# Two experts' overflow in one further pass, and a row normalisation of two VectorE instructions

## What was changed

Ranks over 96 now stand in blocks of 64 columns. Two blocks, of any two experts, share one pass (columns 0 to 63 and 64 to 127). The first such pair is a regular thirteenth pass (`NQ = NP + 1`): it always runs, its experts' weights are loaded by the regular list (as experts 16 and 17, whose true numbers SyncE reads from SBUF), and its gather is issued ahead like the others. Only blocks beyond the first two run in a loop after it. For each block the router's table has seven blocks per expert (`XL`) in place of four; rank r over 96 stands in block (r - 96) // 64 of its expert, in column (r - 96) mod 64 and again 64 columns higher, so that a block can serve as either half of a pass. The list of blocks is built in four parts behind the first four passes. In `RowNorm` the shift, ScalarE's step, the gain and GpSimd's offset go; VectorE computes `(h - mean) * gain` and, after the power, `h * rstd + offset`.

```diff
-MAX_EXTRA = 10
+XCAP = 64
+XL = -(-(TOK - CAP) // XCAP)
+MAX_EXTRA = 14
+NX = MAX_EXTRA // 2
...
         dve.tensor_scalar(s[0:R, t, 13:14], s[0:R, t, 13:14], EPS, None, ALU.add).then_inc(self.var, 1)
-        if t:
-            self.gain(dve, t - 1)
+        h, mean, rstd = self.k.h[0:R, t], s[0:R, t, 12:13], s[0:R, t, 14:15]
+        if t == 0:
+            dve.wait_ge(self.gb_in, 32)
+        ch.link(dve.scalar_tensor_tensor(out=h, in0=h, scalar=mean, in1=self.gb[0:R, 0], op0=ALU.subtract, op1=ALU.mult))
         dve.wait_ge(self.rstd, t + 1)
-        dve.scalar_tensor_tensor(out=s[0:R, t, 15:16], in0=s[0:R, t, 12:13], scalar=-1.0, in1=s[0:R, t, 14:15],
-                                 op0=ALU.mult, op1=ALU.mult).then_inc(self.shift, 1)
+        dve.scalar_tensor_tensor(out=h, in0=h, scalar=rstd, in1=self.gb[0:R, 1], op0=ALU.mult, op1=ALU.add
+                                 ).then_inc(self.done, 1)
...
-        L(tt(slot, rank, base, ALU.add))
+        tt(slot, rank, base, ALU.add)
+        L(tt(base_cap, rank, base_cap, ALU.subtract))
...
-        L(tt(self.valr[:, :, NP:].rearrange("p n (r e) -> p n r e", e=NE), val.unsqueeze(2).to_broadcast([P, 2 * NT, 4, NE]),
-             parts[:, :, 0:4].unsqueeze(3).to_broadcast([P, 2 * NT, 4, NE]), ALU.mult))
...
+        L(dve.scalar_tensor_tensor(out=within, in0=within, scalar=1.0, in1=slot, op0=ALU.add, op1=ALU.mult))
+        L(dve.tensor_scalar(slot, within, 0.5, None, ALU.mult))
+        tt(self.valr[:, :, NP:].rearrange("p n (r e) -> p n r e", e=NE), val.unsqueeze(2).to_broadcast([P, 2 * NT, XL, NE]),
+           parts[:, :, 0:XL].unsqueeze(3).to_broadcast([P, 2 * NT, XL, NE]), ALU.mult)
+        L(dve.scalar_tensor_tensor(out=self.upper[:, 0], in0=over, scalar=float(XCAP), in1=slot, op0=ALU.mult, op1=ALU.add))
+        for a, value in ((0, slot), (XCAP, self.upper[:, 0])):
+            last = tt(self.SL[:, :, a:a + XCAP], cst(k, "slot")[:, a:a + XCAP].unsqueeze(1).to_broadcast([P, 2 * NT, XCAP]),
+                      value.unsqueeze(2).to_broadcast([P, 2 * NT, XCAP]), ALU.is_equal)
...
+        if i == NP:
+            yield from ((NE, 0, XCAP), (NE + 1, XCAP, XCAP))
+            return
...
         for i in range(NP):
             for e in ending(i):
-                if e + NW < NE:
+                if e + NW == NE:
+                    sp.wait_ge(chosen, 1)
+                    for c in range(2):
+                        x = sp.value_load(k.extras[l][0:1, c:c + 1], min_val=0, max_val=NE - 1)
+                        extra.append(bass.ds(x, 1))
+                if e + NW < NE + 2:
                     sp.wait_ge(h_done, i + 1)
-                    load_up(k, sp, l, e % NW, slice(e + NW, e + NW + 1), w_up[e % NW])
+                    load_up(k, sp, l, e % NW, slice(e + NW, e + NW + 1) if e + NW < NE else extra[e + NW - NE], w_up[e % NW])
...
-        for i in range(NP):
+        for i in range(NQ):
             pe.wait_ge(x_kept, 2 * (i + 1))
...
-        further.dve(dve, ch).then_inc(further_ready, 1)
-        further.normalise_weights(dve, ch)
...
             dve.wait_ge(g_turned, i + 1)
             keep_g().then_inc(gT_kept, 1)
+            if i == 0:
+                further.normalise_weights(dve, ch)
+            if i == 1:
+                further.exists(dve, ch)
+            if i == 2:
+                further.choose(dve, ch).then_inc(chosen, 1)
+            if i == 3:
+                further.rows(dve, ch).then_inc(rows_ready, 1)
...
             if i + NW == NP:
-                pool.wait_ge(further_ready, 1)
+                pool.wait_ge(rows_ready, 1)
```

More of the change, by code:

```diff
@@ L1055, in __init__ @@
         self.stats = sb("stats", [P, NT, 16])
-        (self.gb_in, self.var, self.rstd, self.shift, self.normed, self.scaled, self.done) = (
-            k.sem(f"{name}_{n}") for n in ("gain_in", "var", "rstd", "shift", "normed", "scaled", "done"))
+        self.gb_in, self.var, self.rstd, self.done = (k.sem(f"{name}_{n}") for n in ("gain_in", "var", "rstd", "done"))
     def load(self, sp):
@@ L1080, in power @@
         pool.tensor_tensor(s[0:R, t, 14:15], s[0:R, t, 13:14], cst(self.k, "mhalf", R), ALU.pow).then_inc(self.rstd, 1)
[L1082 to L1100, removed]
 class Router:
@@ L1261, in dve @@
         rank, slot = (self.rank[:, i].rearrange("p j t -> p (j t)") for i in range(2))
-        over, within = (self.over[:, i] for i in range(2))
+        over, within, part = (self.over[:, i] for i in range(3))
         dve.tensor_scalar(over, rank, CAP - 0.5, None, ALU.is_gt)
-        L(tt(slot, rank, base, ALU.add))
+        tt(slot, rank, base, ALU.add)
+        L(tt(base_cap, rank, base_cap, ALU.subtract))
         dve.tensor_scalar(within, over, -1.0, 1.0, ALU.mult, ALU.add)
         L(tt(base_cap, base_cap, over, ALU.mult))
-        L(tt(slot, slot, base_cap, ALU.subtract))
+        L(tt(slot, slot, base_cap, ALU.add))
         starts = cst(k, "pass_start").unsqueeze(2).to_broadcast([P, NP - 1, 2 * NT])
@@ L1366, in _ @@
     def _(pool):
[L1367 to L1371, removed]
+        for t in range(NT):
+            norm.power(pool, t)
 NW = 4
@@ L1611, in _ @@
-        further_pairs(pe, body)
+                pe.wait_ge(w_up[c], 32 * j + 32 * (NE // NW + 2))
+            pe.wait_ge(g_ready, j + NQ)
+            for kk in range(KT):
+                for c in range(2):
+                    last = up_rows(kk, c, 1, slice(XCAP * c, XCAP * c + XCAP))
+            last.then_inc(h_done, 1)
+            pe.wait_ge(g_ready, j + NQ + 1)
+            pe.wait_ge(gT_kept, j + NQ)
+            turn_g().then_inc(g_turned, 1)
+            pe.wait_ge(gT_kept, j + NQ + 1)
@@ L1613, in _ @@
+            pe.wait_ge(y_kept, 2 * j + 2 * NQ)
+            for c in range(2):
+                pe.wait_ge(w_down[c], 16 * j + 16 * (NE // NW + 2))
+            for hh in range(2):
+                for f in range(2):
+                    for c in range(2):
+                        last = down_rows(hh, f, c, slice(XCAP * c, XCAP * c + XCAP))
+            last.then_inc(y_done, 1)
+        later_pairs(pe, body)
     @block.scalar
@@ L1685, in _ @@
         ch.n = k.dve_n
-        further.dve(dve, ch).then_inc(further_ready, 1)
-        further.normalise_weights(dve, ch)
-        k.dve_n = ch.n
-        for i in range(NP):
+        for i in range(NQ):
             dve.wait_ge(silu_done, i + 1)
@@ L1916, in _ @@
         def _(pool):
-            for t in range(NT + 1):
-                if t < NT:
-                    norm.power(pool, t)
-                if t:
-                    norm.offset(pool, t - 1)
+            for t in range(NT):
+                norm.power(pool, t)
     k.end_stage()
@@ L1992, in _ @@
                 norm1.moments(dve, ch, t - 1)
-            if t == NT + 1:
-                norm1.gain(dve, NT - 1)
             if t >= 3:
@@ L2008, in _ @@
                 norm1.power(pool, t - 1)
-            if t >= 2:
-                norm1.offset(pool, t - 2)
 def finish(k, st):
@@ L2036, in _ @@
             join.scale(act, t)
-        for t in range(NT):
-            norm.normalise(act, t)
     @block.vector
@@ L2046, in _ @@
             norm.moments(dve, ch, t)
-        norm.gain(dve, NT - 1)
     @block.gpsimd
     def _(pool):
-        for t in range(NT + 1):
-            if t < NT:
-                norm.power(pool, t)
-            if t:
-                norm.offset(pool, t - 1)
+        for t in range(NT):
+            norm.power(pool, t)
 def program(nc, A, stages=9):
```

231 lines of the change are left out of this document (101 added, 130 removed).

## What the kernel has to compute

```
h = layer_norm(DN_ALPHA * h + mix, ln_mix_g, ln_mix_b)
ffn = moe_ffn(h, router_w, router_bias, w1, w3, w2)
h = layer_norm(DN_ALPHA * h + ffn, ln_ffn_g, ln_ffn_b)

layer_norm: ((x - mean) * rsqrt(var + 1e-5) * g + b)
moe_ffn:    two of 16 experts for each token (the best group of four, then the best two in it)
            g = silu(tok @ w1[e]) * (tok @ w3[e]) * gate;  out = sum over the two of g @ w2[e]
```

## Where the time went without the edit

| what | value |
|---|---|
| three runs, median | 1172.7 us (1170.12 to 1174.69) |
| the profiled execution | 1176.0 us, span 1174.2 us |
| TensorE busy | 932.2 us (79%) |
| VectorE busy | 474.6 us (40%) |
| GpSimd busy | 278.7 us (24%) |
| ScalarE busy | 185.7 us (16%) |
| granted TensorE clock, mean | 0.861 of full speed |

### Its profile

One profiled execution on the slowest core, in us unless ns is written; L12 is line 12 of the kernel. 1 busy time (PEld: TensorE's weight loads), 2 busy tenths in 40 slices (PEclk: granted clock), 3 DMA queues, 4 the chain that ended last, 5 costly groups with the idle time before them and its releaser, 6 DMA issues. The chain is left out here.

```text
span 1174.2 us, 13139 instructions
## 1 busy us (share of the span) xinstructions
PE 932.2 (79%) x5000; PEld 510.3 (43%) x5000; DVE 474.6 (40%) x1008; ACT 185.7 (16%) x434; POOL 278.7 (24%) x352
## 2 busy tenths in 40 slices
PE   6999999999999637997459999953866199999800
PEld 5644466666776412424323333323846133333400
DVE  0033434334312489587651211118376631111157
ACT  2100112212302411002001111112112011111121
POOL 0034023301221022254021121113264111211114
PEclk9999999999999855997569999985585599999955
DMA  7323587568541291525359999718561159997251
GB/s 259 116 81 104 185 287 266 181 215 299 189 145 38 83 318 33 171 91 200 127 199 394 396 401 351 260 33 315 207 258 46 38 199 375 388 394 294 104 184 75
DMA packets 85685, 243.63 MB, mean 207 GB/s; under 512 B 11991, under 2 KB 13583, under 8 KB 80358
## 3 DMA queue, kind: packets, MB, share of 16 engines
q1 hardware_dynamic: 75062, 220.76, 52.1%
q0 software_dynamic: 10560, 22.02, 5.2%
HBM read 231.00 MB, written 64.55 MB: 252 GB/s over the span
## 5 line engine op out<-in xcount | busy, mean ns | idle before, releaser
L337 PE MATMUL banks<-expert_w_a,xT 128*128 128x512 f32 x576 | 257.5, 601 | 1.2 <-ACT glu_gate L479 1.2
L337 PEld LDWEIGHTS banks<-expert_w_a,xT 128*128 128x128 f32 x576 | 152.5, 270 | 88.1 <-issue 46.7
L1541 PE MATMUL banks<-expert_w_a,moe_rowsT 128*32 128x512 f32 (+2 forms) x704 | 146.7, 625 | 8.8 <-DVE moe_rowsT L1662 5.3
L1541 PE MATMUL banks<-expert_w_b,moe_rowsT 128*32 128x512 f32 (+1 forms) x640 | 113.2, 594 | 0.0
L521 DVE TENSOR_TENSOR qk_rows<-banks,b_in_chunk 128x512 f32<-128x512 f32 x24 | 16.6, 691 | 190.7 <-PE banks L337 123.9
L1741 POOL DMA_INDIRECT results<-moe_results,moe_put_column x28 | 28.3, 1011 | 265.6 <-DVE moe_results L1671 254.6
L1541 PEld LDWEIGHTS banks<-expert_w_a,moe_rowsT 128*32 128x32 f32 (+2 forms) x704 | 46.0, 127 | 94.2 <-issue 86.7
L1665 DVE TENSOR_TENSOR moe_gated<-moe_silu,banks 128x256 f32<-128x256 f32 x28 | 11.8, 420 | 173.9 <-ACT moe_silu L1619 173.9
L1550 PE MATMUL banks<-expert_w_a,moe_gatedT 128*32 128x512 f32 (+2 forms) x352 | 73.1, 597 | 3.5 <-DVE moe_gatedT L1668 3.5
L603 POOL TENSOR_TENSOR rope_parts<-qk_rows,constants 128x128 f32<-128x128 f32 x24 | 19.0, 790 | 195.9 <-DVE qk_rows L521 195.9
L452 ACT ACTIVATE probs<-scores,neg_max 128x128 f32<-128x128 f32 (+1 forms) x96 | 40.0, 418 | 137.3 <-DVE neg_max L539 137.3
(11 more groups left out here) (289 smaller groups left out, 1320.3 us busy)
## 6 DMA issues: line engine op xcount, KB each, us to landing
expert_w_a<-in_moe_w SPq DMA_DIRECT2D x60, 1024.0 KB, 10.7
expert_w_b<-in_moe_w SPq DMA_DIRECT2D x48, 1024.0 KB, 12.7
expert_w_a<-in_w_in SPq DMA_DIRECT2D x10, 2048.0 KB, 8.3
out_s_attn<-in_cache_attn_w SPq DMA_DIRECT2D x8, 2044.0 KB, 18.4
expert_w_a<-in_cache_attn_w SPq DMA_DIRECT2D x32, 256.0 KB
join_results<-results SPq DMA_DIRECT2D x16, 512.0 KB
q_broadcast<-sample_q SPq DMA_DIRECT2D x8, 512.0 KB
rows<-h SPq DMA_DIRECT2D x8, 512.0 KB
```

The lines of the kernel that those rows point to most:

```text
L337: last = pe.matmul(bank(k, u % 2), tile_cols(kk, c // 3, t), W[:, (c + 1) % 2, kk], start=kk == 0, stop=kk == KT - 1)
L1541: return pe.matmul(out, XT[:, kk, rows], w13(slot)[:, :, kk], start=kk == 0, stop=kk == KT - 1)
```

## Expected

Expert stages were taken as bound by TensorE with transfers just keeping up, norms by VectorE's chain. Terms -31.2 + 3.4 - 6.4 - 8.0 + 1.1 - 2.8 = -43.9 us gave 1129 at the median; 8-in-10 range 1121 to 1141.

## Measured

New time over old: 0.963, so faster.

The changed kernel takes 1129.75 us (median of four runs, 1123.91 to 1130.17), the kernel before 1171.89 beside it: a ratio of 0.963, interval 0.9597 to 0.9663, 42 us less. 1129 was forecast. The profiled execution of after happens to be the shortest of the four, 1123.9 us with a span of 1122.0, and it is 6.2 us short already where the change begins (the first moments of layer 0's mixer norm stand at 524.71 instead of 530.94); so the two traces are compared from there on. The profiled execution of before is 4.1 us longer than the median of its runs, so that differences between the two traces come out larger than the 42 us between the medians.

A forecast was written before the change was run, and what follows sets the result against it.

The forecast's parts named there:

- The expert stages: Both layers' expert stages: a regular thirteenth pass replaces two further passes in series, 15.6 us less a layer, -31.2 together.
- The term itself: End of layer 0's expert stage: the last hand-over moves from 780.85 to 765.24, 15.6 us less; layer 1 taken the same.
- the stage ends would stay equal: After the last hand-over of each expert stage: scatter, landing and leaving the loop unchanged, within 1 us either way.
- The weights: Extra experts' weights for the thirteenth pass: usual landing 10.7 us, so no wait; bounds 0 and 2.2 us a layer.
- The tables: Table of further passes in four pieces behind passes 0 to 3: grown instruction 1.8 us, hidden in idle VectorE, cost nothing.
- The longest piece: Longest table piece on VectorE between expert passes: 5.0 us, against 6.83 us of idle VectorE.
- The router: Router of both layers: larger product and more small operations add 1.7 us a layer, +3.4; bounds 2 and 6 for both.
- The normalisation: Four norm stages, two VectorE instructions replacing four steps: 7.19 instead of 8.13 us per tile, -16.1; rival of no gain 0.08.
- The power's end: GpSimd's power in each norm tile: ends 0.41 us past VectorE's first new instruction; bounds hidden altogether or 0.57.
- Waits for gain and shift: First tile of norm stages: VectorE waits some 4.5 us in layer 0's mixer norm, +0.6 first feed-forward norm, +0.3 last stage.
- A later pair: Rival, expert stages: a loop pair still runs after the thirteenth pass at about 15.5 us, stages gain nothing, 1160 us; chance 0.02.
- a stall of TensorE: Slower rival, expert stages: table pieces overrun, TensorE's clock falls to 1.2 GHz, up to 12.2 us more a pass; chance 0.02.

## Review

### Why the prediction came out

The forecast's sum was -43.9, the medians moved by -42.1, the traces by -46.0. That the absolute time was met to within 1 us is in part luck: the interval of the ratio is 3.9 us wide to each side, and the terms below err by 4.1 us one way and 1.5 and 1.1 the other.

**The expert stages** (-31.2; -35.4 in the traces). The term itself, 780.85 to 765.24, met its size in both layers: 15.60 and 15.68. On top came 4.1 us that were not forecast: 2.1 before the gate of pass 11 in layer 0, mostly the wait of 1.89 us that is absent now, less 0.4 lost there in layer 1, and first gates 0.7 and 1.6 earlier. Most of this is probably no gain of the new passes: 3.1 of the 4.1 us show in the same places with the old passes too, in the run with the new normalisation alone. Without them the traces' -46.0 is about -43, near the 42 of the medians. The wait for weights is absent in the traces of all kernels with the new passes and smaller, 1.2 us in two, in the other with the old; whether the change removes the rest of it or the order of landings merely fell so is not settled. That the stage ends would stay equal was 0.4 and 1.1 us wrong in this trace; in the traces of the other runs without a later pair the way from the last copy to the first join is 13.3 to 13.8 us in either layer, so most of the 1.1 belongs to this execution.

**The weights.** No wait, as taken; the landing that the change met (12.3 in the middle) was slower than the 10.7 used and well inside the 17.1.

**The tables.** Two products of 1.79 us (1.8 was taken), hidden. The longest piece is not the one that the prediction summed up (5.0 us, behind pass 1) but that behind pass 3, 5.4 us, also hidden. The two runs that moved the pieces show what the cover is worth, 10.3 and 11.7 us of the touched part.

**The router.** 1.5 a layer in place of 1.7.

**The normalisation** (-16.1; -15.0). The power's end at 0.41 past the first instruction was exact; missing was the 0.10 from its signal to the start of the second, hence 7.26 and not 7.19. Waits for gain and shift were 4.21, 1.12 and 0.62 (about 4.5, 0.6 and 0.3 were taken). All four stages came within 0.5 us. These waits differ from one execution to the next (2.13 in place of 0.62 in the last stage of the run with the new normalisation alone), so that part of this closeness is luck as well.

**The rivals.** Two of their prices were wrong, though neither happened. A later pair costs 32.5 us, not 15.5: the step that failed is "the way from one hand-over to the first of the pair's multiplications and through it", which left out that GpSimd's gather stands behind the landing of the last scatter. The way itself was sized about rightly, 15.4 us from the turns on without the slower clock; 14.3 us until the rows are there and 2.85 of slower multiplication come on top. And a stall of TensorE of 3.4 to 4.8 us costs its length and 1.4 to 2.6 us of slower clock, not up to 12.2 a pass.

### What to carry to other kernels

A pass at the pace of its neighbours can be priced from the spacing of their gates, if its weights and rows are asked for by the same lists; the same pass in a loop behind them cost nearly three times that here (32.5 against 12.2 us), because its rows were gathered only when the last scatter had landed. A small step on another engine between two long VectorE instructions is worth a look at which engine does it: the power took 0.57 us alone and 1.52 beside VectorE's instruction, the root on ScalarE 0.20. What is fetched for the first tile of a stage can be asked for earlier: in the stage before, where here the DMA engines moved nothing from 515 to 525 us, or ahead of loads that are wanted later.

### What the hardware showed unexpectedly

TensorE's granted clock falls around short stops and is soon back: with 3.4 and 3.6 us of standing in layer 0 it is 0.83 over a window of 8 us, and the window after it shows 1.00 or 0.96; after the 1.89 us of the earlier trace rows no fall shows. The next up-multiplication is 1.4 to 2.6 us longer, and not by the length of the stop: the same 3.41 us were followed by 1.43 more in layer 0 and 2.63 more in layer 1. Why was not tried. In the first feed-forward norm the clock stays low although TensorE is busy. A window over its pooling products, after:

```profile
782.00:815.00 33.00, 29.07 (x133) 28.30 (x134) 24.93 (x31) 4.29 (x8) 6.08 (x4) 0.55 0.85 317
```

29 of 33 us busy, at a granted clock of 0.55: the level of 1.2 GHz nearly throughout, with stops of 0.2 to 2 us between tiles. What keeps it there was not tried.
